# A two-layer decoder step: convolution norm sums added on GpSimd, one-row means, and forget sums moved

## What was changed

Five things are done. (1) GpSimd adds the four convolution rows into one (`mean`) as their taps end, and the four rows of squares into one, per half; `conv_mean` and `conv_variance` then multiply one row by ones where they multiplied four. The taps are reordered so that rows 0 and 1 end first, then 2, then 3. (2) `conv_variance` moves behind tile 0 of `cd_out`, the square root moves ahead of ScalarE's work for `cd_out`, and the reciprocal is made in two halves, one behind tile 1 and one behind tile 2. (3) In the three deferred norms VectorE adds the eighth row into `rstd` as well, so that the mean's product has one row, not two. (4) The sums of the cached log forget values move ahead of the norm's mean. (5) The `warm` semaphore is replaced by VectorE's own counter.

```diff
+TAPS_BEHIND = (0, 0, 3, 6)
+TILES_TAPPED = (113, 120, 124)
...
             def conv_norm(j):
-                if j == 0:
-                    conv_deviation()
-                elif j == 1:
+                if j == 1:
                     conv_out()
...
+            conv_deviation()
             halves_before_ln("cd_out", 3, conv_norm)
...
+            def conv_row(k):
+                return pj2[:, CD_GATE + k, :]
+
+            pool.wait_ge(d_sampled, D_SAMPLE_STEPS + 1)
+            pool.wait_ge(d_tap, TILES_TAPPED[0])
+            nc.gpsimd.tensor_tensor(mean[:], conv_row(0), conv_row(1), ALU.add).then_inc(cv_row, 1)
+            for k in (2, 3):
+                pool.wait_ge(cv_row, k - 1)
+                pool.wait_ge(d_tap, TILES_TAPPED[k - 1])
+                nc.gpsimd.tensor_tensor(mean[:], mean[:], conv_row(k), ALU.add).then_inc(cv_row, 1)
+            for h in range(2):
+                cols = slice(HT * h, HT * h + HT)
+                pool.wait_ge(cv_sq, h + 1)
+                nc.gpsimd.tensor_tensor(squares_d[:, 0:2, cols], squares_d[:, 0:2, cols], squares_d[:, 2:4, cols], ALU.add)\
+                    .then_inc(cv_added, 1)
+                pool.wait_ge(cv_added, 2 * h + 1)
+                nc.gpsimd.tensor_tensor(squares_d[:, 0, cols], squares_d[:, 0, cols], squares_d[:, 1, cols], ALU.add)\
+                    .then_inc(cv_added, 1)
+
             pool.wait_ge(pages_free, 4 + 64)
             pool.dma_start(O["kt"], pj2[:, CD_K:CD_K + 4, :]).then_inc(out_sent, 16)
...
-            pe.wait_ge(warm, 1)
+            pe.wait_ge(dve_own, 1)
...
             def mean_sums(idx):
                 for h in range(2):
-                    nc.tensor.matmul(ps[:, 6 + h, 0:HT], ones, rstd[:, HT * h:HT * h + HT], start=True, stop=False)
-                for h in range(2):
-                    mm = nc.tensor.matmul(ps[:, 6 + h, 0:HT], ones, x[:, KD - 1, HT * h:HT * h + HT], start=False, stop=True)
+                    mm = nc.tensor.matmul(ps[:, 6 + h, 0:HT], ones, rstd[:, HT * h:HT * h + HT], start=True, stop=True)
...
             def conv_mean(h):
                 if h == 0:
-                    pe.wait_ge(d_tap, 4 * CF_TAPS)
+                    pe.wait_ge(cv_row, 3)
                     pe.wait_ge(l_copied, 1)
                 else:
-                    pe.wait_ge(d_sampled, D_SAMPLE_STEPS + 1)
                     pe.wait_ge(past_copied, 1)
-                for k in range(4):
-                    mm = nc.tensor.matmul(ps[:, 6 - h, 0:HT], ones, pj2[:, CD_GATE + k, HT * h:HT * h + HT], start=k == 0, stop=k == 3)
-                mm.then_inc(cv_mean, 1)
+                nc.tensor.matmul(ps[:, 6 - h, 0:HT], ones, mean[:, HT * h:HT * h + HT], start=True, stop=True).then_inc(cv_mean, 1)

             def conv_variance(h):
-                pe.wait_ge(cv_sq, h + 1)
+                pe.wait_ge(cv_added, 2 * h + 2)
                 pe.wait_ge(cv_centered, h + 1)
-                for k in range(4):
-                    mm = nc.tensor.matmul(ps[:, 6 - h, 0:HT], ones, squares_d[:, k, HT * h:HT * h + HT], start=k == 0, stop=k == 3)
-                mm.then_inc(cv_var, 1)
+                nc.tensor.matmul(ps[:, 6 - h, 0:HT], ones, squares_d[:, 0, HT * h:HT * h + HT], start=True, stop=True).then_inc(cv_var, 1)
...
-            conv_variance(0)
-            conv_variance(1)
-            product_halves("cd_out", 4 * KD, cd_rows, 0)
+            def variance_behind(m):
+                if m == 0:
+                    conv_variance(0)
+                    conv_variance(1)
+
+            product_halves("cd_out", 4 * KD, cd_rows, 0, variance_behind)
...
             def residual(name, idx):     # and the same in second_halves
-                        if m == KD - 2:
-                            dve.sem_inc(ln_part, 1)
...
+                V.tensor_tensor(rstd[:], rstd[:], x[:, KD - 1, :], ALU.add).then_inc(ln_part, 1)
...
+            dve.wait_ge(lf_in, 16 * PAGES * NB)
+            lfp = lf_pages[:].rearrange("p g b h -> p g (b h)")
+            V.memset(lf_later[:, PAGES - 1, :], 0.0)
+            link(V.tensor_copy(lf_later[:, PAGES - 2, :], lfp[:, PAGES - 1, :]))
+            for g in range(PAGES - 3, -1, -1):
+                link(V.tensor_tensor(lf_later[:, g, :], lf_later[:, g + 1, :], lfp[:, g + 1, :], ALU.add))
+            dve.sem_inc(later_in, 1)
             mean_of_rows(1)
             center(1, range(0, 4))
             taken(0)
             center(1, range(4, KD))
             taken(1)
             add_squares(1)
             taken(2)
-
-            dve.wait_ge(lf_in, 16 * PAGES * NB)
-            (the same eight lines)
             inverse_deviation(1)
...
             def taps(count, tiles):
-                    t = min(range(tiles), key=lambda t: (tapped[t], t))
+                    t = min(range(tiles), key=lambda t: (tapped[t] + TAPS_BEHIND[t] if tapped[t] < CF_TAPS else 4 * CF_TAPS, t))
...
+            def conv_inverse(h):
+                dve.wait_ge(cv_std, 1)
+                link(V.reciprocal(rstd[:, cols(h)], rstd[:, cols(h)]))
+
+            first_half("cd_out", 0)
             conv_variance(0)
             conv_variance(1)
-            first_half("cd_out", 0)
             first_half("cd_out", 1)
+            conv_inverse(0)
             first_half("cd_out", 2)
-            dve.wait_ge(cv_std, 1)
-            link(V.reciprocal(rstd[:], rstd[:]))
+            conv_inverse(1)
             first_half("cd_out", 3)
```

More of the change, by code:

```diff
@@ L227, in bass_hybrid_step @@
         x_in = [sem(f"x_in{i}") for i in range(5)]
-        warm = sem("warm")
         par_in = sem("par_in")
@@ L299, in bass_hybrid_step @@
             sem(n) for n in ("m_part", "m_rows", "r_ready", "past_copied", "l_copied"))
-        cv_mean, cv_centered, cv_sq, cv_var, cv_taken, cv_std, cv_scaled, cv_out = (
-            sem(n) for n in ("cv_mean", "cv_centered", "cv_sq", "cv_var", "cv_taken", "cv_std", "cv_scaled", "cv_out"))
+        cv_mean, cv_centered, cv_sq, cv_var, cv_taken, cv_std, cv_scaled, cv_out, cv_row, cv_added = (
+            sem(n) for n in ("cv_mean", "cv_centered", "cv_sq", "cv_var", "cv_taken", "cv_std", "cv_scaled", "cv_out", "cv_row", "cv_added"))
         block = ctx.enter_context(nc.Block())
@@ L1970, in hidden @@
                     pair(m)
-            V.memset(q_wide[:], 0.0).then_inc(warm, 1)
+            link(V.memset(q_wide[:], 0.0))
             link(V.memset(qblk[:], 0.0))
@@ L2545, in _ @@
                     conv_center(n - CONV_AT - 1)
-            assert tapped == [CF_TAPS] * 4
+            assert tapped == [CF_TAPS] * 4 and (max(tap_of[0:2]), tap_of[2], tap_of[3]) == TILES_TAPPED, tap_of
             mask_values(1)
```

## The computation

```python
def _layernorm(x, g, b):
    mu = jnp.mean(xf, axis=-1, keepdims=True)
    var = jnp.mean(jnp.square(xf - mu), axis=-1, keepdims=True)
    return ((xf - mu) * lax.rsqrt(var + EPS) * g + b).astype(x.dtype)
...
def _mixer_cd(x, past, conv_prev, p):
    q, k, v, f, a, gate = _split(x @ w_in, CD_SPLITS)
    logf = jax.nn.log_sigmoid((f + b_f).astype(F32))
    ... o_c = forgetting attention over the prompt, or over cached pages ...
    u = a * jax.nn.sigmoid(gate)
    y_d, conv_state = _causal_dwconv(u, conv_prev, conv_w)      # 31 taps, width 512
    y_d = jax.nn.silu(_layernorm(y_d + conv_b, ln_g, ln_b))
    out = jnp.concatenate([o_c.reshape(b_, l_, -1), y_d], axis=-1) @ w_out
```

## Where the time went without the edit

| | |
|---|---|
| median of 3 runs | 1359.19 us (1356.72 to 1360.09) |
| profiled execution, its own time | 1352.92 us |
| its span in the trace | 1351.1 us |
| TensorE busy (matmul) | 1320.2 us, 98% |
| VectorE busy | 784.9 us, 58% |
| ScalarE busy | 453.0 us, 34% |
| GpSimd busy | 538.7 us, 40% |
| mean granted TensorE clock | 0.995 of full |
| chain that ended last | PE 89%, DVE 4%, SP queue 3%, DMA 2%, ACT 1%, issue 1% |

### Its profile

The page is one execution under the profiler, slowest core; times in us unless marked ns, Lnnn a source line. Parts: engine busy times, 40 slices in busy tenths (PEclk is TensorE's granted clock), DMA queues, the critical chain, the costliest instruction groups (busy, mean ns, idle before and its releaser), DMA issues.

```text
span 1351.1 us, 28559 instructions
## 1 busy us (share of the span) xinstructions
PE 1320.2 (98%) x11644; PEld 1253.8 (93%) x11644; DVE 784.9 (58%) x1012; ACT 453.0 (34%) x602; POOL 538.7 (40%) x240
## 2 busy tenths in 40 slices
PE   9999999999999999999999998899999999999996
PEld 8999999999999999999989973479999999999996
DVE  3365775787644552332888968757687644440045
ACT  3332233443332232221534235544433333231123
POOL 3333323456556654343200011013365655554351
PEclk9999999999999999999999999999999999999998
DMA  6222242323333233222699989943232333332211
GB/s 254 79 79 65 77 95 61 88 66 111 81 111 86 87 116 105 88 80 64 207 338 310 329 278 404 403 170 95 79 90 84 91 93 93 86 120 87 89 40 63
DMA packets 84573, 180.47 MB, mean 134 GB/s; under 512 B 25994, under 2 KB 26123, under 8 KB 83987
## 3 DMA queue, kind: packets, MB, share of 16 engines
q1 hardware_dynamic: 83810, 175.50, 39.5%
q0 software_dynamic: 688, 3.92, 1.0%
HBM read 173.33 MB, written 6.05 MB: 133 GB/s over the span
## 4 chain that ended last, share of the span: by engine, by line
PE 89%; DVE 4%; SPq 3%; DMA 2%; ACT 1%; issue 1%; ACTq 0%; DVEq 0%
PE ps L1107 80%; PE ps L1528 2%; SPq L384 2%; DMA pages<-in_cache_v 1%; PE ps L1265 1%; PE ps L1625 1%; PE ps L1369 0%; ACT x L559 0%; DVE x L1886 0%; DMA x<-in_xt 0%; PE ps L1404 0%; PE ps L1499 0%; DVE gcum L1990 0%; DVE gla_s L2176 0%; DVE pj L2576 0%
## 5 line engine op out<-in xcount | busy, mean ns | idle before, releaser
L930 POOL TENSOR_TENSOR wl<-raw,wh 128x1024 fp32r<-128x1024 f32 (+1 forms) x163 | 450.6, 2764 | 513.5 <-ACT wh L442 508.5
L1107 PE MATMUL ps<-xh,wh 128*128 128x260 f32 x2112 | 433.6, 286 | 2.8 <-DVE pj L1732 1.2
L1107 PE MATMUL ps<-xl,wh 128*128 128x260 f32 x2112 | 428.0, 284 | 0.0
L1107 PE MATMUL ps<-xh,wl 128*128 128x260 f32 x2112 | 426.6, 284 | 0.0
L442 ACT ACTIVATE wh<-raw 128x1024 fp32r<-128x1024 f32 (+1 forms) x178 | 198.9, 1118 | 532.2 <-PE ps L1107 532.2
L1107 PEld LDWEIGHTS ps<-xh,wh 128*128 128x128 f32 x2112 | 329.5, 190 | 9.8 <-issue 7.1
L1107 PEld LDWEIGHTS ps<-xl,wh 128*128 128x128 f32 x2112 | 328.8, 189 | 0.0
L1107 PEld LDWEIGHTS ps<-xh,wl 128*128 128x128 f32 x2112 | 327.4, 189 | 0.0
L1107 PE MATMUL ps<-hh,wh 128*128 128x260 f32 x704 | 142.1, 283 | 0.0
L1107 PE MATMUL ps<-hh,wl 128*128 128x260 f32 x704 | 141.5, 282 | 0.0
L1107 PE MATMUL ps<-hl,wh 128*128 128x260 f32 x704 | 141.3, 282 | 0.0
(11 more groups left out here) (365 smaller groups left out, 1472.4 us busy)
## 6 DMA issues: line engine op xcount, KB each, us to landing
raw<-in_w_f_in SPq DMA_DIRECT2D x88, 512.0 KB, 3.6
pages<-in_cache_kt SPq DMA_DIRECT2D x128, 256.0 KB, 4.3
pages<-in_cache_v SPq DMA_DIRECT2D x128, 256.0 KB, 4.9
raw<-in_w_f_out SPq DMA_DIRECT2D x32, 704.0 KB, 4.1
raw<-in_w_ab_in SPq DMA_DIRECT2D x23, 512.0 KB, 3.6
raw<-in_w_cd_in SPq DMA_DIRECT2D x20, 512.0 KB, 5.5
raw<-in_w_ab_out SPq DMA_DIRECT2D x8, 512.0 KB, 3.6
raw<-in_w_cd_out SPq DMA_DIRECT2D x8, 512.0 KB, 6.4
```

Of the source, the lines that this page charges most:

```text
L930: nc.gpsimd.tensor_tensor(wl[:, j % SPLIT, 0:b * P], raw[:, j, 0:b * P], wh[:, j % SPLIT, 0:b * P].bitcast(F32), ALU.subtract).then_inc(w_ ...
L1107: mm = nc.tensor.matmul(out[h], w[:, slot, block_at * P:block_at * P + P], rows[k][:, HT * h:end if h else HT], start=start and a, stop=st ...
```

## Measured

About level: a run takes 0.16% more time than it did.

The changed kernel takes 1359.12 us (median of 19 runs, 1356.33 to 1361.02) against 1356.47 us for the kernel before in 19 runs beside it. The ratio is 1.0016, 95% interval 1.0009 to 1.0023: slower by about 2.2 us (the two medians lie 2.65 us apart), clear of the noise and well under a per cent.

A forecast was written before the change was run, and what follows sets the result against it. TensorE, busy for 98% of the span, was taken to bound the kernel. An optimistic -4.9 us, plus 1.3 and 2.0 us for GpSimd's interference, gave -1.6 us: 1357.6 us, range 1353.0 to 1361.0, no measurable change likeliest (0.61).

The forecast's parts named there:

- the move: Input projection: forget sums moved before the mean make it about 3 us late; TensorE waits about 2.5 us, 2.0 charged.
- The hold by GpSimd: GpSimd adds hold VectorE's work beside them, as when a 0.7 us VectorE add took 2.48 us, ending with GpSimd's.
- The one-row means: Three deferred norms: each mean loses four TensorE records of about 0.234 us, 3 x 0.94 = 2.8 us saved.
- The convolution's norm: Around the output projection: -1.6 + 1.3 + 0.5 - 1.0 = -0.8 us for all its terms.
- the gain up to the last value sums: Convolution means go from 8 records to 2 twice; 1.6 us saved on TensorE up to the last value sums.
- GpSimd's adds of the squares: They run as VectorE finishes the cached tokens' outputs, which gate the output projection; 1.3 of the 1.6 us given back.
- The variance behind tile 0: Output projection: the variance's four remaining records return behind tile 0, costing 0.5 us.
- The wait for VectorE: TensorE's 0.99 us wait for VectorE is removed by the halved, earlier reciprocal; 1.0 us saved.
- Nearly free: Variance in its old place, the wait ahead of the output projection: almost no cost, ending as the first operand came.

## Review

### Why the prediction was wrong

**The main cause.** The kernel became slower because the sums of the cached log forget values were moved ahead of the norm's mean in the input projection of the second layer. There they collide with GpSimd's adds. The mean came 3.45 us late (5.40 us behind the start of its product, before 1.95), TensorE waited 2.85 us for a PSUM bank that VectorE empties after the mean, and then ran at half clock for a while, which lost another 1.7 us. With the sums alone put back TensorE went from that norm's product for the mean to its product for the squares in 15.48 us in place of 20.06, and the kernel went from a ratio of 1.0016 to 0.9992. With the sums alone moved in the kernel before, it went to 1.0014. With the convolution's norm put back instead it stayed at 1.0013.

**The step that failed.** The prediction gave the move a net price of 2.0 us ("TensorE would wait about 2.5 us; I charge 2.0"). The mechanism of the wait was right, and so nearly were its sizes: the mean 3 us late (measured 3.45), the wait 2.5 (measured 2.85). The term was 4.6 us in that stretch (20.06 - 15.48, with the one-row means in both): 2.85 of wait and 1.7 of clock. What was left out is the granted clock, which the prediction put at nothing without a reason: TensorE stood still from about 647.6 to 650.46, and the clock then was 0.79, 0.50 and 0.86 in three windows of 2 us. That this clock has two levels and follows how busy TensorE has recently been is in the Trainium skill ("TensorE: Matmul & The Clock Gate", section "What's actually happening"); the trace agrees, with 0.50 of 2.4 GHz for TensorE's window behind the wait and 1.00 where nothing waited. The 1.7 us are from the windows of this trace; where the convolution's norm was put back the same place lost as much (0.85, 0.50 and 0.80).

**The number and the direction.** The sum was -1.6 us, and the change measured +2.2. That the forecast time of 1357.6 us lies only 1.5 from the measured 1359.12 is luck: it was counted from 1359.19, a median of three runs of the kernel before, where 19 runs gave 1356.47.

**The hold by GpSimd** was called right, from one VectorE add that took 2.48 us in place of 0.70. One detail of that row was misread: the add did not end with GpSimd's, at 245.76 us, but 0.56 behind it, at 246.32, so it was held and then did its own work. The 14 forget adds took 3.60 us alone, 5.68 across one GpSimd add and 7.87 across two. When that GpSimd add was made to wait for them, they took 3.60 again, TensorE's wait fell to 0.77 us, and the whole kernel was level with the one before (ratio 0.9999, interval 0.9990 to 1.0008). The Trainium skill ("SBUF — State Buffer", section "Who interferes with whom") says that a VectorE instruction with two SBUF inputs contends with a GpSimd instruction that reads SBUF, over a shared pair of ports that works as an exclusive lock. The traces agree: the held adds of two SBUF rows end only behind GpSimd's add, and VectorE's centring, which reads PSUM beside one SBUF row, took 2.52 us for four rows beside it or not. The copy of the forget values, which reads one SBUF row, was held too: 2.32 us, ending 0.05 us behind GpSimd's add, where ahead of one it took 0.13.

**The one-row means** (the eighth row added on VectorE, so that TensorE multiplies one row) were put at 3 x 0.94 = 2.8 us. Each measured 0.87 to 0.89 us, in the third only when the forget sums were put back (16.35 to 15.48): 2.6 us. Right. But in the input projection the two parts don't add. Moved alone in the kernel before, the sums cost 1.6 us of the stretch, with a wait of 1.36 us and no loss of clock; together with the one-row means they cost 4.6. The wait is 1.49 us longer there: the shorter product brings TensorE to the late bank 0.88 us sooner, and VectorE's add of the eighth row (0.69 us) starts the sums later, so that the mean comes 5.40 us behind the start of its product in place of 4.79. The loss of clock came on top. The prediction priced the two parts apart.

**The convolution's norm** was put at -1.6 + 1.3 + 0.5 - 1.0 = -0.8 us and came to +1.5 us in one pair of traces (34.07 against 32.56 us from its first mean to the projection's tile 6, with the forget sums put back). Its terms: the gain up to the last value sums was 1.58 us (predicted 1.6). GpSimd's adds of the squares held the cached tokens' outputs and left 0.32 of it, so 1.26 was given back (predicted 1.3). The variance behind tile 0 cost 0.86, not 0.5; by the prediction's own 0.234 us a record its four records make 0.94. The wait for VectorE fell from 0.99 to 0.41, not to nothing. And 1.59 us were missing in the sum: with fewer products ahead, and the variance no longer filling the wait for the operand, TensorE stood idle for 4.58 us and ran tile 0 at half clock (4.78 us from its start to VectorE's add, before 3.19). When each of the two means was multiplied four times over and eight products that nobody reads were put ahead of the projection, the clock stayed at 1.00 and tile 0 took 3.17 us, but these products took most of what they gave: the stretch shrank by 0.23 us. "Nearly free" was said of the variance in its old place. In the trace of before it was more than free there, since the clock held.

The 1.5 us hang on that. The trace of before is one in which the clock held around the output projection, and this is not so in every execution: with the convolution's norm put back the same stretch took 34.25 us, with a clock of 0.64 in one window, as long as in the three traces that have the convolution's change without the added products (34.07, 34.34 and 34.82). How often the clock falls there in the kernel before is not known, so the price of this part stays open between about nothing and 2 us.

**The sum.** From the stretches of the two traces: -0.89 - 0.89 + 3.71 + 1.78 = +3.7 us, against about 2.2 us by the ratio (1.2 to 3.1). The trace of before lies 3.5 us under its kernel's median, and the 1.78 us are not the same in every execution. Another 0.85 us between the traces stand in no term: from the squares' product of the input projection to the convolution's first mean TensorE took 224.69 us before and 225.54 after, 225.2 to 226.5 in the traces of the other five kernels, and it waited there for the DMA of the cached pages, 6.8 to 11.6 us in all by the trace. So the sum is not settled to better than a microsecond or two. What is settled is the move: 2.0 us charged and 4.6 measured, of which the omitted loss of clock is 1.7. At the output projection the same omission is worth 1.6 us in one trace.

### What to carry to other kernels

Before moving VectorE work into an idle stretch, look at what GpSimd does in that stretch: here a chain of 14 short two-input adds grew by about 2.1 us for each GpSimd add of 2.4 us that fell among them, and making that GpSimd instruction wait was the cheaper order. On a TensorE-bound kernel, price a new wait of TensorE as the wait plus what the lower clock behind it may take (here 1.7 us behind a wait of 2.85, nothing behind one of 1.36), and ask of every product that is removed whether it was filling a wait. Price parts that touch the same wait together, since a gain ahead of a late operand only lengthens the wait. And look at the clock in more than one execution before a microsecond is put down to a change.

### What the runs showed of the hardware

- Behind a wait of 1.36 us for a bank the granted clock stayed at 1.00. Behind a wait of 2.85 us at the same place it fell to 0.50. Ahead of the output projection of the changed kernel it had fallen behind idle pieces of 0.54 and 1.38 us that stood close together, before the long wait began (eight records at 893.76 us took 1.12 us); with the forget sums put back and the same two pieces the same eight records took 0.66 us, and the clock fell later, in the wait of 4.58 us. With the work of the kernel before it fell there in one trace (0.64) and not in two others.
- Which of the two engines is held is a matter of a few tenths of a microsecond: the copy of 64 values took 0.13 us when it started 0.24 us ahead of GpSimd's add, and 2.32 us when it started 0.37 us behind the start of one.
